# A hybrid decoder layer: first transfers and the mixer's opening in another order

**Profiler page.** The page is one execution under the profiler, slowest core; times in us unless marked ns, Lnnn a source line. Parts: engine busy times, 40 slices in busy tenths (PEclk is TensorE's granted clock), DMA queues, the critical chain, the costliest instruction groups (busy, mean ns, idle before and its releaser), DMA issues.

```text
span 1226.6 us, 23102 instructions; the slowest of 8 cores (1218.9 to 1226.6 us)
## 1 busy us (share of the span) xinstructions
PE 1128.7 (92%) x7358; PEld 565.5 (46%) x7492; DVE 647.8 (53%) x1128; ACT 468.3 (38%) x846; POOL 438.3 (36%) x596
## 2 busy tenths in 40 slices
PE   0699997999999799889999999999999999999994
PEld 0345544545554455444444554444444444444441
DVE  1367662578888768312223555245444444453557
ACT  2577553667777555222222533211111111111243
POOL 3302902045555554133222223333333333333253
PEclk9999997999999999999999999999999999999998
DMA  9894012112323473069512803441617171715024
GB/s 184 193 199 76 36 43 41 40 20 46 46 36 54 69 90 40 18 85 103 129 53 73 185 2 53 100 72 51 105 35 138 35 138 35 138 39 99 19 120 164
DMA packets 103869, 98.16 MB, mean 80 GB/s; under 512 B 26991, under 2 KB 85871, under 8 KB 103720
## 3 DMA queue, kind: packets, MB, share of 16 engines
q0 software_dynamic: 54480, 38.31, 24.8%
q1 hardware_dynamic: 49272, 58.36, 16.3%
HBM read 111.93 MB, written 24.63 MB: 111 GB/s over the span
## 4 chain that ended last, share of the span: by engine, by line
PE 53%; issue 1%; DVE 1%; ACT 1%; POOL 0%; POOLq 0%; DVEq 0%; ACTq 0%
PE bank L2290 19%; PE bank L2326 17%; PE bank L2269 5%; PE bank L2232 3%; PE bank L2240 3%; PE bank L2244 3%; PE bank L2236 2%; PE bank L2348 1%; PE bank L2256 1%; DVE arena L2497 1%; PE bank L2315 1%; ACT arena L2414 0%; ACT arena L2382 0%; DVE arena L2514 0%; DVE arena L2473 0%
## 5 line engine op out<-in xcount | busy, mean ns | idle before, releaser
L2290 PE MATMUL bank<-arena 128*128 128x512 bf16 (+1 forms) x1256 | 234.6, 343 | 2.9 <-ACT arena L2382 1.6
L2326 PE MATMUL bank<-arena 128*128 128x512 bf16 x998 | 223.8, 379 | 6.8 <-DVE arena L2497 4.4
L2557 POOL TENSOR_TENSOR arena<-arena 128x512 bf16<-128x512 bf16 x128 | 134.8, 1055 | 222.6 <-ACT arena L2394 222.6
L2394 ACT ACTIVATE arena<-bank 128x512 bf16<-128x512 f32 (+1 forms) x136 | 79.5, 585 | 351.9 <-PE bank L2290 347.8
L2497 DVE TENSOR_TENSOR arena<-arena,bank 128x512 f32<-128x512 f32 x256 | 174.5, 687 | 68.4 <-PE bank L2326 66.2
L2290 PEld LDWEIGHTS bank<-arena 128*128 128x128 bf16 x1280 | 108.1, 98 | 122.5 <-issue 4.3
L2326 PEld LDWEIGHTS bank<-arena 128*128 128x128 bf16 x1024 | 97.7, 98 | 122.9 <-issue 7.2
L2514 DVE SCALAR_TENSOR_TENSOR arena<-arena,bank 128x128 f32<-128x128 f32 x128 | 36.0, 343 | 149.8 <-PE bank L2348 149.6
L1275 PE MATMUL bank<-arena 128*128 128x512 bf16 x378 | 93.0, 389 | 1.9 <-PEq L406 1.5
L2571 POOL TENSOR_TENSOR arena<-arena 128x512 bf16<-128x512 f32 (+1 forms) x29 | 28.9, 1005 | 98.3 <-DVE arena L2436 73.8
L530 PE MATMUL bank<-arena 128*128 128x512 bf16 (+1 forms) x264 | 62.4, 387 | 1.1 <-DVE arena L756 0.4
(11 more groups left out here) (245 smaller groups left out, 1786.3 us busy)
## 6 DMA issues: line engine op xcount, KB each, us to landing
arena<-xin SPq DMA_DIRECT2D x32, 512.0 KB, 10.7
arena<-w_up POOLq DMA_DIRECT2D x8, 1024.0 KB, 14.7
arena<-w_down POOLq DMA_DIRECT2D x8, 1024.0 KB, 19.7
arena<-sssm SPq DMA_DIRECT2D x16, 512.0 KB, 6.1
nss<-arena SPq DMA_DIRECT2D x16, 512.0 KB, 3.7
yout<-arena SPq DMA_DIRECT2D x16, 512.0 KB, 2.6
gzd<-arena SPq DMA_DIRECT2D x16, 256.0 KB, 2.1
arena<-sssm POOLq DMA_DIRECT2D x16, 256.0 KB, 4.7
```

Of the source, the lines that this page charges most:

```text
L2290: i = e.matmul(banks[6 + m % 2][:, o:o + n], lhsT=wup[p % 2][:, kc, f * 128:(f + 1) * 128], rhs=hT[:, kc, c0:c0 + n], start=(kc == 0), sto ...
L2326: i = e.matmul(banks[down_bank[m]][:, :], lhsT=upT[k % 2][:, f, j0:j0 + 128], rhs=wdn[p % 2][:, f, half * 512:(half + 1) * 512], start=(f ...
L2394: e.activation(out=rl[m % 2][:, 0:c], in_=banks[6 + m % 2][:, 0:c], func=AF.Relu).then_inc(*rl_set.up(k, w))
L2557: i = e.tensor_tensor(out=upT[k % 2][:, w, 0:n], in0=r[:, 0:n], in1=r[:, 0:n], op=ALU.mult)
```

**Timings so far.**

- median of 3 runs: 1226.28 us
- profiled execution: 1228.17 us, span 1226.6 us
- TensorE busy: 1128.7 us (92%)
- VectorE, ScalarE, GpSimd busy: 53%, 38%, 36%
- z weights: issued, median to landing: 2.87 and 3.8 us, 41.1 us
- bytes moved by DMA, 20 to 40 us: 240 to 269 GB/s
- TensorE busy, 260 to 400 us: 154.2 of 160 us

**Reference program.**

```python
h = _rmsnorm(x, norm1)
q, k, v, z, xbc, dt_raw, g_a, g_b = _split(h @ w_in)
a_out = sliding_window_attention(q, k, v, sinks)       # prompt and sample rows
# mixer
xbc = silu(causal_conv(xbc) + bias)
dt = jax.nn.softplus(dt_raw + dt_bias)
y = ssd(xbc, dt, -exp(a_log), state)                   # chunks of 128 rows
y = (y + xh * d_skip) * silu(z)
m_out = rmsnorm(y) * ssm_norm
merged = sigmoid(g_a) * (a_out @ w_oa) + sigmoid(g_b) * (m_out @ w_ob)
x = x + merged @ w_o
x = x + jnp.square(relu(_rmsnorm(x, norm2) @ w_up)) @ w_down
```

**Modification.** Another order of the same work.

The norm weights are the second transfer of SyncE's queue, before x tile 1. GpSimd issues the z weights after rstd(3). ScalarE takes Exp and Ln of dt at the end of phase A, in the last step of the sample attention. In the opening of phase B the sample projection comes after the second P and before the first Q on TensorE, and its copy first on VectorE. GpSimd makes the heads of the first two tiles right after clearing `carry`, then clears the state, runs heads two tiles ahead of tails, and makes the mask copies (`md`) and issues the first load of the old state after the fifth tail. No work is added or left out.

```diff
                     load_x(0)
+                    e.dma_start(out=nw, in_=vecs[:, 0, :]).then_inc(*nw_in.up("nw"))
                     load_x(1)
-                    e.dma_start(out=nw, in_=vecs[:, 0, :]).then_inc(*nw_in.up("nw"))
...
+                        else:
+                            act.wait_ge(padded, "dt")
+                            act.wait_ge(dt_step, 16)
+                            e.activation(out=dt_all[:, :, :], in_=dt_all[:, :, :], func=AF.Exp).then_inc(*dt_exp.up("exp"))
+                            act.wait_ge(dt_exp, "exp")
+                            e.activation(out=dt_all[:, :, :], in_=dt_all[:, :, :], func=AF.Ln, bias=1.0).then_inc(*dt_exp.up("ln"))
...
-                    for j in range(2):
-                        e.dma_start(out=wz[:, :, j * 512:(j + 1) * 512],
-                                    in_=w_in[:, 768 + j * 512:1280 + j * 512].rearrange("(kc p) n -> p kc n", p=128)).then_inc(*wz_in[j].up("wz"))
                     pool.wait_ge(half_ready, "set")
                     rstd(0)
                     rstd(1)
...
                     rstd(3)
+                    for j in range(2):
+                        e.dma_start(out=wz[:, :, j * 512:(j + 1) * 512],
+                                    in_=w_in[:, 768 + j * 512:1280 + j * 512].rearrange("(kc p) n -> p kc n", p=128)).then_inc(*wz_in[j].up("wz"))
                     e.memset(vcpad[:, :, :, :], 0.0).then_inc(*padded.up("cache"))
...
                     for n in range(AHEAD):
                         conv_proj(*PR[n])
+                        if n == 1:
+                            for half, blks in halves:
+                                wait_bank(pe, "sp", half)
+                                for a, blk in enumerate(blks):
+                                    for kc in range(8):
+                                        i = e.matmul(bank("sp", half)[:, a * 64:(a + 1) * 64], lhsT=wx[:, kc, blk * 128:(blk + 1) * 128], rhs=hT[:, kc, SC0:SC0 + 64],
+                                                     start=(kc == 0), stop=(kc == 7))
+                                i.then_inc(*sproj.up(half))
                         if n:
                             conv_mm(*PR[n - 1])
...
-                        if n == 3:
-                            for half, blks in halves:
-                                wait_bank(pe, "sp", half)
...
-                    act.wait_ge(dt_step, 16)
-                    e.activation(out=dt_all[:, :, :], in_=dt_all[:, :, :], func=AF.Exp).then_inc(*dt_exp.up("exp"))
-                    act.wait_ge(dt_exp, "exp")
-                    e.activation(out=dt_all[:, :, :], in_=dt_all[:, :, :], func=AF.Ln, bias=1.0).then_inc(*dt_exp.up("ln"))
...
                     e.memset(carry[:, :, :], 0.0).then_inc(*zeroed.up("carry"))
+                    pool.wait_ge(zeroed, "carry")
+                    head(*PR[0])
+                    head(*PR[1])
                     e.memset(hst, 0.0).then_inc(*zeroed.up("hst"))
                     e.memset(hst_bf, 0.0).then_inc(*zeroed.up("hst_bf"))
-                    for b in range(2):
-                        i = e.tensor_copy(out=heads(md[b], 8), in_=SEL.unsqueeze(2).to_broadcast([128, 8, 128]))
-                    i.then_inc(*zeroed.up("md"))
-                    pool.wait_ge(zeroed, "md")
-                    load_h0b(0)
                     for n in range(AHEAD):
-                        head(*PR[n])
                         tail(*PR[n])
+                        if n + 2 < AHEAD:
+                            head(*PR[n + 2])
+                        if n == 4:
+                            for b in range(2):
+                                i = e.tensor_copy(out=heads(md[b], 8), in_=SEL.unsqueeze(2).to_broadcast([128, 8, 128]))
+                            i.then_inc(*zeroed.up("md"))
+                            pool.wait_ge(zeroed, "md")
+                            load_h0b(0)
```

More of the change, by code:

```diff
@@ L219, in build_program @@
         dt_step = signal("dt_add", range(NTL))
+        dt_exp = signal("dt_exp", ["exp", "ln"])
         def phase_A():
@@ L1032, in phase_B @@
                 take("P", *PR[n])
+                if n == 1:
+                    take("sp", 0)
+                    take("sp", 1)
                 if n:
@@ L1040, in phase_B @@
                         take("ac", k)
-                if n == 3:
-                    take("sp", 0)
-                    take("sp", 1)
                 if n == 4:
@@ L1068, in phase_B @@
             zeroed = signal("b_zeroed", ["dA3", "ones", "carry", "hst", "hst_bf", "md"])
-            dt_exp = signal("dt_exp", ["exp", "ln"])
             dA_set = signal("dA_set", [0, 1, 2, "x"])
@@ L1793, in _ @@
                     for n in range(AHEAD):
[L1794 to L1797, removed]
+                        if n == 0:
                             for half, blks in halves:
@@ L1801, in _ @@
                                 e.tensor_copy(out=raws[:, blks[0]:blks[0] + k, 48:112], in_=bank("sp", half)[:, 0:k * 64].rearrange("p (a c) -> p a c", a=k)).then_inc(*sraw.up(half))
+                        if n:
+                            add_one(*PR[n - 1])
+                            conv_out(*PR[n - 1])
                         if n == 2:
```

**Effect.** Run time stayed within half a per cent, down by 0.22%.

The changed kernel takes 1224.38 us (median of 20 runs) against 1227.24 us for the kernel before (20 runs); the ratio is 0.9978, with a 95% interval of 0.9968 to 0.9987. So the change gives 2.9 us, where 11 were forecast, and the time lies just above the range of 1207 to 1223 us. The direction was right and the size wrong.

What follows compares the result with a forecast made beforehand. TensorE was taken as the bound, standing still at two places ahead of long stretches in which it is busy 96% and more. Sum: 1226.3 - 3 (transfers) - 8 (mixer's opening) = 1215 us, range 1207 to 1223.

Steps and rivals of the forecast that it cites:

- Tile 4 lands some 3.5 us earlier: Start of phase A: z weights issued after rstd(3) leave x tiles 1 to 4 more bandwidth; gain 3 us, bounds 1 to 4.
- 6.3 MB at 240 to 270 GB/s: Start's transfers, from near 28 us: the remaining bytes end near 53 us, just before z wants its weights at 54 us.
- The strongest way to slower: Late z weights: TensorE waits 4 us, 10 us at half clock, sample projection at half clock too; 1234 us, no separate chance.
- The wait of 3.16 us ahead of the first Q goes: Mixer's opening: early head copy and the sample projection filling its place remove TensorE's wait; gain 3.2 us.
- Some 6 of 12 us at half clock come back: Mixer's opening: without the wait, the lower clock lasts only the first 5 us; gain 5 us.
- The opening as a whole: Mixer's opening: removed wait and recovered clock together, 3.2 + 5 = 8 us of gain, bounds 3 to 10.
- Exp and Ln fall into idle time of ScalarE: End of phase A: Exp and Ln moved ahead use time in which ScalarE is idle; no size given.
- the masks have slack: Mixer's opening: masks and their stores come some 4 us later relative to the rest, with slack before the first chunk.

**Why the forecast had the direction and not the size.**

Main cause: two of the moved pieces each made a new wait of TensorE. The z weights, issued after GpSimd's fourth reciprocal root (rstd(3)), landed after TensorE wanted them, and the sample rows' projection, moved away from its place in the mixer's opening, no longer covered work that ScalarE was behind with. Together they cost 6.6 of the 8.1 us that are missing from the 11: with the z weights issued some 5 us earlier (after rstd(1)) and the projection back in its place, the kernel took 1218.19 us, 9.5 below the kernel before (1227.67 beside it), and not 2.9. The rest goes with a term that was too large: 5 us were forecast from the clock, and with both waits gone it gave 2.1 (4.3 us less at half clock in the opening, in the mean of eight cores).

How the two share the 6.6 us isn't settled. With the projection alone put back the kernel took 1223.52 us, ratio 0.9958 against 0.9978, which is 2.5 us, with intervals (0.9946 to 0.9971, 0.9968 to 0.9987) that just overlap; issuing the z weights earlier then gave 4.9 us more (0.9918, interval 0.9905 to 0.9932). With the second half of the z weights not loaded at all, and the projection left where the change had put it, the kernel took 1222.5 us (0.9961), 2.1 us less than the changed kernel, with intervals that overlap as well.

The z weights: in the changed kernel they are issued from 27 to 30 us, and their second half lands at 52 to 58 us, while TensorE wants it at 53 to 56; seven of eight cores wait, up to 2.4 us. With the two transfers moved and nothing else, the waits went up to 5.5 us, with 3.4 to 6.8 us at half clock after the longest ones, and the kernel took 1228.92 us, no less than before (ratio 1.0007). With the weights issued from 22 to 25 us instead, no core waited.

The projection: it had been the work under which ScalarE finished its copies of the cumulative sums. The opening is a row of projections (P) with a convolution (Q) after each. Moved ahead of the first Q, the sample projection left a wait of 2.0 to 2.3 us ahead of the fourth Q on all eight cores: on the slowest, ScalarE copies the fourth P only at 213.1 us, behind the sums, though that P had ended at 209.0 and TensorE ran out of work at 211.6. On five cores a stretch at half clock followed. With the projection put back that wait is gone, and the opening from the first P to the seventh takes 29.9 us in the mean of eight cores and not 33.1.

Point by point:

- *Tile 4 lands some 3.5 us earlier and the first q projection with it; gain 3 us.* The start is right, the size of its step wasn't, and the gain did not last. Tile 4 landed 6.9 us earlier in the mean of eight cores (26.9 for 33.8 us) and the first q projection started 4.5 us earlier. It is the z weights' traffic that had held it: with them alone back at their old place the first q projection was at 37.2 us again, as before, although the norm weights still came second and the first transposes 5.9 us earlier. By the Trainium skill, DMA: Bandwidth & Descriptors, Issuing engines are not separate DMA queues, transfers started from several engines run on the same 16 DMA engines and interleave; that run agrees, with 37.2 us against 32.7. At the first P 3.4 us were left in the profiled execution, but with the two transfers alone changed the mean of the eight cores over 12 executions fell by 0.8 us only. On the slowest core of the changed kernel the first q projection could have come earlier still: ScalarE had squared tile 3 at 27.1 us, while GpSimd stood in two memsets until 29.3 before it made that tile's reciprocal root. A different order there wasn't tried.
- *6.3 MB at 240 to 270 GB/s end near 53 us, just before z wants its weights at 54.* This step failed. The rate was read from 20 to 40 us; in the changed kernel it was 273 GB/s from 20 to 30 us but 202 from 30 to 58, and the kernel before had already 206 from 40 to 50. The second half landed at 55.3 us in the mean of eight cores and at 58.0 on the latest, so that 2 us in the mean and 5 at worst were missing in an estimate whose slack was 1 us, and one landing had been forecast for eight cores.
- *The strongest way to slower: z weights late, TensorE waits 4 us and falls to half clock; 1234 us.* It was named, as a rival of little weight, and its first half is what happened on single cores (5.8 us of wait and 6.8 us at half clock on one core of the kernel with the projection put back). It took away gain and did not make the kernel slower. Its price was not the sum of its parts either: 4 us of wait, 5 for 10 us at half clock and 3 for the projection are 12, not 8.
- *The wait of 3.16 us ahead of the first Q goes; 3 us of work are moved, not added.* This step failed too. The wait went, but the forecast looked only at where the projection came, and not at what it had covered in the place that it left: 2.2 of the 3.2 us came back three tiles later. With the projection put back, 3.0 us of idle time are gone for good.
- *Some 6 of 12 us at half clock come back, 5 us of gain.* Mis-sized, twice. First in the sum: if 5 of the 12 us stay at half clock, 7 are won, and a matmul group takes 3.57 us at half clock for 1.89 at full, so that they are worth 3.5 us and not 5. Second, the long stretch at half clock (13.7 us) belonged to two of the eight cores; the other six had 3.4 us after the same wait. Over the opening the mean is 9.4 us at half clock before, 6.7 in the changed kernel, and 5.1 with both faults mended, which is worth 2.1 us.
- *The opening as a whole: 8 us, with 3 to 10 as bounds.* From the first P to the seventh it gave 2.1 us in the mean of eight cores (35.2 to 33.1), and with the opening alone changed the kernel took 1226.76 us (ratio 0.9990), 1.2 below the kernel before: this term is the larger part of what is missing. With the projection put back it gave 5.1 us (30.1).
- *Exp and Ln fall into idle time of ScalarE; the masks have slack.* Right as far as the traces show: with the opening alone changed the first P starts 0.2 us earlier in the mean of eight cores, so phase A does not pay for Exp and Ln, and in the 100 us after the seventh P TensorE stands idle 2.5 us in the mean of eight cores of the changed kernel, 2.4 in the kernel before. From there to the last matmul the lead shrinks only from 5.5 to 4.8 us.

The sum: 11 us forecast, 2.9 measured, 9.5 (1227.67 to 1218.19) with both new waits gone. The range was not that of its terms: their bounds add up to 4 and 14 us of gain, which is 1222 to 1212 us, and its lower end of 1207 had no term behind it. Why the landing of the z weights spreads by 6 to 8 us between the cores of an execution, and why the slowest core lies further above the mean in some of these kernels than in others, stays open.

**What to carry to other kernels.**

Before filler work is moved into a wait, look at what it covers where it stands: ask of each engine whether it is behind at that point. When a transfer is put off to let others pass, take the rate from the stretch in which it will run, and the landing and the clock from all cores and not from the one that the page shows; a deadline met by 1 us on one core is missed on some of eight. Before a long stretch at half clock is priced, look whether the other cores have it too. And a single profiled execution can lie a few us off the median of its kernel, as those of five kernels here did by 1.5 to 3 us.

**What the runs showed of the hardware that was not expected.**

- The same wait of 3.1 us was followed by 3.4 us at half clock on six cores and went with 13.7 us in a row on two, in one execution of one program; in the changed kernel the wait of 2.2 us was followed by none on three cores (1, 2 and 6), by 3.4 us on four and by 6.8 us on core 0.
- The same 2 MB of z weights took 24.4 us from issue to landing on one core of the changed kernel (issued at 27.8, landed at 52.2 us) and 27.1 on another (30.9 and 58.0); with the projection put back it was 25.8 and 30.9 us (28.4 and 54.2, 30.9 and 61.8).
- In the changed kernel ScalarE's first copy in the mixer's opening (of the first P) has a table load of 1.28 us ahead of it, at 191.65 us, though the tanh table had been in use just before the phase's end. The copy ended near 193.5 us, when TensorE's second P was over as well; with the projection put back, a wait of 0 to 0.38 us was left at the first Q. The Trainium skill, ScalarE: Activation LUTs, What ACT_TABLE_LOAD costs, gives about 1283 ns for the load itself; the trace agrees with 1.28 us.
